# Output projection in seven half-size products instead of eight, on a one-core fp32 hybrid GLA/HGRN2 kernel

**Profiler page.** One profiled execution on the slowest core, in us unless ns is written; L12 is line 12 of the kernel. 1 busy time (PEld: TensorE's weight loads), 2 busy tenths in 40 slices (PEclk: granted clock), 3 DMA queues, 4 the chain that ended last, 5 costly groups with the idle time before them and its releaser, 6 DMA issues.

```text
span 2874.0 us, 38189 instructions
## 1 busy us (share of the span) xinstructions
PE 2841.4 (99%) x14534; PEld 2333.7 (81%) x14534; DVE 1525.2 (53%) x2004; ACT 1274.9 (44%) x1683; POOL 166.4 (6%) x281
## 2 busy tenths in 40 slices
PE   6999999999999999999999999999999999999998
PEld 4888888788887888888888888888888888888887
DVE  6455455644556444564555635546355463645634
ACT  3643336433473334633446433464335633355332
POOL 1010000100001000010000100001000010000100
PEclk9999999999999999999999999999999999999999
DMA  8223442233422443324432243322433224342232
GB/s 322 95 82 119 132 147 89 82 132 129 138 89 81 132 133 133 96 74 138 141 124 92 74 150 128 127 90 73 155 124 128 92 75 156 110 135 88 80 125 73
DMA packets 90205, 336.40 MB, mean 117 GB/s; under 512 B 9936, under 2 KB 10192, under 8 KB 88464
## 3 DMA queue, kind: packets, MB, share of 16 engines
q1 hardware_dynamic: 89744, 333.45, 34.9%
q10 hardware_dynamic: 256, 0.20, 0.0%
HBM read 316.63 MB, written 16.78 MB: 116 GB/s over the span
## 4 chain that ended last, share of the span: by engine, by line
PE 98%; DMA 1%; DVE 0%; ACT 0%; SPq 0%; POOL 0%; issue 0%; POOLq 0%; DVEq 0%; ACTq 0%
PE A L1041 46%; PE F L1052 33%; PE A L1103 12%; PE R L1139 1%; PE F L1166 1%; PE A L1181 1%; PE F L1160 1%; DMA ada_w<-in_ada 1%; PE R L1132 1%; PE R L1166 0%; PE R L1206 0%; PE R L1205 0%; PE R L1181 0%; PE R L988 0%; PE A L999 0%; DVE ada_w L721 0%
## 5 line engine op out<-in xcount | busy, mean ns | idle before, releaser
L676 DVE TENSOR_TENSOR w_lo<-w_raw,w_hi 128x1024 fp32r<-128x1024 f32 (+1 forms) x480 | 588.6, 1226 | 1051.0 <-ACT w_hi L453 1048.6
L453 ACT ACTIVATE w_hi<-w_raw 128x1024 fp32r<-128x1024 f32 (+1 forms) x480 | 507.3, 1057 | 753.3 <-PE A L1041 480.6
L1041 PE MATMUL A<-w_hi,h_hi 128*128 128x512 f32 (+1 forms) x1536 | 582.6, 379 | 0.0
L1041 PE MATMUL A<-w_lo,h_hi 128*128 128x512 f32 (+1 forms) x1536 | 572.9, 373 | 0.0
L1041 PE MATMUL A<-w_hi,h_lo 128*128 128x512 f32 (+1 forms) x1536 | 572.6, 373 | 0.0
L1052 PE MATMUL F<-h_hi,w_hi 128*128 128x512 f32 x1408 | 553.8, 393 | 0.0
L1052 PE MATMUL F<-h_hi,w_lo 128*128 128x512 f32 x1408 | 548.2, 389 | 0.0
L1052 PE MATMUL F<-h_lo,w_hi 128*128 128x512 f32 x1408 | 548.2, 389 | 0.0
L1041 PEld LDWEIGHTS A<-w_hi,h_hi 128*128 128x128 f32 x1536 | 288.3, 188 | 60.8 <-issue 9.0
L1041 PEld LDWEIGHTS A<-w_hi,h_lo 128*128 128x128 f32 x1536 | 288.5, 188 | 51.7
L1041 PEld LDWEIGHTS A<-w_lo,h_hi 128*128 128x128 f32 x1536 | 288.7, 188 | 47.7 <-issue 0.2
(11 more groups left out here) (180 smaller groups left out, 2790.4 us busy)
## 6 DMA issues: line engine op xcount, KB each, us to landing
w_raw<-in_w_stream SPq DMA_DIRECT2D x464, 512.0 KB, 3.5
xy<-in_x SPq DMA_DIRECT2D x8, 2048.0 KB, 8.7
result<-xy SPq DMA_DIRECT2D x32, 512.0 KB, 3.5
xf<-in_xt SPq DMA_DIRECT2D x30, 512.0 KB, 4.2
xn<-in_x SPq DMA_DIRECT2D x28, 512.0 KB, 4.9
ada_w<-in_ada SPq DMA_DIRECT2D x12, 1024.0 KB, 20.0
w_raw<-in_w_stream SPq DMA_DIRECT2D x16, 544.0 KB, 6.0
xy<-in_x SPq DMA_DIRECT2D x4, 512.0 KB, 13.9
```

The source lines that it names most:

```text
L453: AF(w_hi[:, s % RING, 0:n], w_raw[:, s % RAW, 0:n], ACT.Copy).then_inc(w_hi_done.sem, 1)
L676: V.tensor_tensor(w_lo[:, s % RING, 0:n], w_raw[:, s % RAW, 0:n], w_hi[:, s % RING, 0:n].bitcast(fp32), ALU.subtract).then_inc(w_split.sem, 1)
L1041: last = mm(A[t][:, 0:width], src[ia][:, k, t * P:(t + 1) * P], w_[iw][:, s % RING, kk * width:(kk + 1) * width], start=(k == 0 and n == 0 ...
```

**Timings so far.**

| what | value |
|---|---|
| device time, median of 3 | 2875.67 us (2875.24 to 2876.72) |
| profiled execution: its time, its span | 2875.79 us, 2874.0 us |
| mean granted TensorE clock | 0.998 of full |
| TensorE matmul busy | 2841.4 us, 99% |
| weight load busy | 2333.7 us, 81% |
| VectorE busy | 1525.2 us, 53% |
| ScalarE busy | 1274.9 us, 44% |
| GpSimd busy | 166.4 us, 6% |
| DMA | 336.40 MB, mean 117 GB/s |

**Reference program.**

```python
mod = silu(c) @ ada_w + ada_b
shift, scale, gate = split(mod, 3)
h = rms_norm(x, norm_w) * (1 + scale) + shift
p = h @ w_in                                  # 1024 x 4624 columns
gq, gk, gv, gz, glr, hq, hf, hi, hz, mg = split(p)
# two gated linear recurrences read at the end of 64-token chunks give o_g, o_h
g_a, g_b = split(sigmoid(mg + merge_b), 2)
m = g_a * (o_g @ w_up_gla) + g_b * (o_h @ w_up_hgrn)
x = x + gate * (m @ w_out)                    # 4096x1024 @ 1024x1024
return rms_norm(x, final_norm_w)
```

**Modification.** The 512 tokens and the 1,024 features of `m` are cut in halves, and so are both sides of `w_out`. With A for `m` (first index: half of the tokens) and B for the gated weight (gate x w_out), the block is computed in Winograd's form with seven products in place of eight:

S1 = A21 + A22, S2 = S1 - A11, S3 = A11 - A21, S4 = A12 - S2; T1 = B12 - B11, T2 = B22 - T1, T3 = B22 - B12, T4 = B21 - T2.

The products come in the order A11 B11, A12 B21, A22 T4, S1 T1, S2 T2, S4 B22, S3 T3. Each takes two slots of 12 matmuls, so that the projection has 14 slots and the block 66. Three pairs of banks hold running sums; VectorE adds a bank to `x` in the slots of `ADDS`, and in some a bank goes on accumulating after it was read. The weight combinations, with the gate multiplied in, are made once by GpSimd in the first block and stored in HBM (`pieces`). The sums of `m` are made per block, three quarters by GpSimd and one by VectorE, and split by ScalarE and VectorE. Features are visited in the order 0, 4, 1, 5, 2, 6, 3, 7. The gate's part of the modulation moves from before the first block into its slots 1 to 7. The weight load runs four slots ahead, three in the last six slots. The next block's input is normalized at slots 49, 60, 65, 65 (before 49, 51, 53, 56). `x` is loaded in slots 54 and 56 into two buffers, and the stores of a block are issued at slot 3 of the next.

```diff
-SLOTS = OUT0 + 8
+SLOTS = OUT0 + 14
+FEAT = [0, 4, 1, 5, 2, 6, 3, 7]
+PRODUCTS = [("m", 0, 0, 0, True), ("m", 1, 0, 1, True), ("m", 1, 1, 2, True), ("s", 1, 1, 1, True),
+            ("s", 0, 0, 0, False), ("s", 1, 0, 1, False), ("s", 0, 1, 0, False)]
+B11, B21, T4, T1, T2, B22, T3 = 0, 2, 4, 6, 8, 10, 12
+BANK_READ = {3: 2, 4: 4, 5: 8, 6: 10}
+ADDS = {3: [(1, 0, 0, 0, 0), (1, 1, 1, 0, 0)],
+        5: [(0, 0, 0, 0, 1), (0, 1, 1, 0, 2)],
+        6: [(2, 0, 2, 0, 0), (2, 1, 3, 0, 0)],
+        7: [(1, 0, 2, 1, 0), (1, 1, 3, 1, 0)],
+        9: [(0, 0, 0, 1, 0), (0, 1, 1, 1, 0)],
+        11: [(1, 0, 0, 1, 9), (1, 1, 1, 1, 10)],
+        13: [(0, 0, 2, 0, 5), (0, 0, 2, 1, 7), (0, 1, 3, 0, 6), (0, 1, 3, 1, 8)]}
+ROWS_DONE = (11, 12, 14, 16)
-XN_AT = [49, 51, 53, 56]
+X_SCALE_AT = [49, 60, 65, 65]
+H_LOW_AT = [50, 61, 65, 65]
+RAW_AT = [s % RAW if s < 60 else (s - 60) % 3 for s in range(SLOTS)]
-ADA_DVE = [5, 5, 6, 6, 3, 6]
+ADA_DVE = [5, 5, 6, 6, 8, 8]
...
 # SyncE
-                    if s == 38:
-                        sp.wait_ge(slot_done.sem, slot_done.at(b, UP_AT[0] + 1))
-                        sp.dma_start(xy[:, :, :], x[bass.ds(b * T, T), :]
...
+                    if s in (54, 56):
+                        if s == 54:
+                            sp.wait_ge(up_used.sem, up_used.at(b, 8))
+                        for t in (0, 1) if s == 54 else (2, 3):
+                            if s == 56:
+                                sp.wait_ge(s_lo_done.sem, s_lo_done.at(b, t - 1))
+                            sp.dma_start(xy(t), x[bass.ds(b * T + t * P, P), :]).then_inc(xy_in[t // 2].sem, 16)
+                    if s == 3 and not first:
+                        store_out(b, -NT)
...
 # GpSimd, per block and pair of features
+                G(c[:, late], a[:, late], c[:, late], ALU.add).then_inc(m_link.sem, 1)
+                pool.wait_ge(m_link.sem, m_link.at(b, 3 * jp + 1))
+                G(a[:, late], a[:, early], a[:, late], ALU.subtract).then_inc(m_link.sem, 1)
+                pool.wait_ge(m_link.sem, m_link.at(b, 3 * jp + 2))
+                G(a[:, early], c[:, late], a[:, early], ALU.subtract).then_inc(m_link.sem, 1)
+                pool.wait_ge(m_link.sem, m_link.at(b, 3 * jp + 3))
+                G(c[:, early], c[:, early], a[:, early], ALU.subtract).then_inc(s_sum.sem, 1)
...
 # ScalarE
+                    for jp, at in ((0, OUT0 - 1), (1, OUT0 - 1), (2, OUT0), (3, OUT0 + 1)):
+                        if s == at:
+                            s_high(b, jp)
+                    if s == OUT0 + 12:
+                        for t in (0, 1):
+                            y_square(b, t)
...
+                    if s == SLOTS - 1:
+                        for t in (2, 3):
+                            y_square(b, t)
...
 # VectorE
-                    if s in (OUT0 + 3, OUT0 + 7):
...
-                            V.tensor_tensor(y_tmp, A[t][:, :], gate_bc[:, cols_], ALU.mult).then_inc(out_used.sem, 1)
-                            dve.wait_ge(out_used.sem, out_used.at(b, 4 * n + t + 1))
-                            ins = V.tensor_tensor(xy[:, t, cols_], xy[:, t, cols_], y_tmp, ALU.add)
...
+                    for jp, at in ((0, OUT0), (1, OUT0), (2, OUT0 + 1), (3, OUT0 + 2)):
+                        if s == at:
+                            two = slice(2 * jp, 2 * jp + 2)
+                            dve.wait_ge(s_hi_done.sem, s_hi_done.at(b, jp + 1))
+                            V.tensor_tensor(s_lo[:, two, :], m_raw[:, two, :], s_hi[:, two, :].bitcast(fp32),
+                                            ALU.subtract).then_inc(s_lo_done.sem, 1)
+                    if s - OUT0 in ADDS:
...
+                        for pair_, tt, t, half, behind in ADDS[i]:
+                            if behind:
+                                dve.wait_ge(y_add.sem, y_add.at(b, behind))
+                            tile = xy(t)[:, half * 512:half * 512 + 512]
+                            V.tensor_tensor(tile, tile, OUT_BANK[pair_][tt][:, :], ALU.add).then_inc(y_add.sem, 1)
...
 # TensorE
-                    n, part = divmod(s - OUT0, 4)
-                    if n == 0:
-                        pe.wait_ge(m_split.sem, m_split.at(b, 2 * part + 2))
-                        token_major(b, s, part, 4, 2, 512, m_, up_used, (7, 7, 8, 8))
-                    else:
-                        token_major(b, s, part, 4, 2, 512, m_, out_used)
+                    n, q = divmod(s - OUT0, 2)
+                    kind, f, half, pair_, fresh = PRODUCTS[n]
...
+                    if n == 3:
+                        pe.wait_ge(s_lo_done.sem, s_lo_done.at(b, 2 * q + 2))
+                    if n >= 3 and q == 0:
+                        pe.wait_ge(y_add.sem, y_add.at(b, BANK_READ[n]))
+                    src = m_ if kind == "m" else s_
+                    for tt in range(2):
+                        at = half * (T // 2) + tt * P
+                        for kk in range(2):
+                            for n_, (ia, iw) in enumerate(PASSES):
+                                last = mm(OUT_BANK[pair_][tt][:, :], src[ia][:, 2 * (2 * q + kk) + f, at:at + P],
+                                          w_[iw][:, s % RING, kk * 512:(kk + 1) * 512],
+                                          start=(fresh and q == 0 and kk == 0 and n_ == 0),
+                                          stop=(q == 1 and kk == 1 and n_ == 2), skip_group_check=True)
+                    last.then_inc(slot_done.sem, 1)
...
+                    if first and s == 4:
+                        pe.wait_ge(f_copied.sem, f_copied.at(b, 4))
+                    if first and s in (4, 6):
+                        modulation(4 + s // 6)
```

More of the change, by code:

```diff
@@ L50 @@
 XR_AT = 48
-XN_AT = [49, 51, 53, 56]
-assert SLOTS == 60 and SLOTS % RAW == 0 and SLOTS % RING == 0
-ADA_DVE = [5, 5, 6, 6, 3, 6]
-ACT_LINKS, DVE_LINKS = 14, 23
+X_SCALE_AT = [49, 60, 65, 65]
+H_LOW_AT = [50, 61, 65, 65]
+assert SLOTS == 66 and SLOTS % RING == 0
+RAW_AT = [s % RAW if s < 60 else (s - 60) % 3 for s in range(SLOTS)]
+RAW_NTH = [RAW_AT[:s].count(RAW_AT[s]) for s in range(SLOTS)]
+RAW_NEXT = [next(n for n in range(s + 1, 2 * SLOTS) if RAW_AT[n % SLOTS] == RAW_AT[s]) for s in range(SLOTS)]
+ADA_DVE = [5, 5, 6, 6, 8, 8]
+ACT_LINKS, DVE_LINKS = 14, 19
 def slot_width(s):
@@ L257, in build @@
         first_xf_in = [sem(f"first_xf_in{j}") for j in range(4)]
-        ada_in = [[sem(f"ada_in{n}{half}") for half in "ab"] for n in range(4)]
+        ada_in = [[sem(f"ada_in{n}{half}") for half in "ab"] for n in range(6)]
         ada_sum, ada_pe, mod_copied, modT, mod_col, c_ready, mod_ready = (
@@ L331, in _, with store_out, body @@
                 sp.dma_start(wa2[32 * t:32 * t + LR, :], mod_in[:, :]).then_inc(const_in, 16)
-            def body(b, last):
-                for s in range(SLOTS):
-                    if not (last and s + RAW >= SLOTS):
-                        sp.wait_ge(w_split.sem, w_split.at(b, s + 1))
-                        load_w((s + RAW) % SLOTS)
-                    if s == 38:
-                        sp.wait_ge(slot_done.sem, slot_done.at(b, UP_AT[0] + 1))
-                        sp.dma_start(xy[:, :, :], x[bass.ds(b * T, T), :]
-                                     .rearrange("(t p) d -> p t d", p=P)).then_inc(xy_in.sem, 16)
+            def store_out(b, since):
+                for t in range(NT):
+                    sp.wait_ge(y_ready.sem, y_ready.at(b, since + t + 1))
+                    sp.dma_start(out[bass.ds(b * T + (since + t) * P, P), :], xy(t)).then_inc(out_stored.sem, 16)
+            def body(b, last, first=False):
+                for s in range(SLOTS):
+                    if first and s == 0:
+                        sp.wait_ge(ada_pe, 4)
+                        sp.wait_ge(modT, 4)
+                        load_ada(5)
+                    if not (last and RAW_NEXT[s] >= SLOTS):
+                        sp.wait_ge(w_split.sem, w_split.at(b, s + 1))
+                        if RAW_NEXT[s] == OUT0:
+                            sp.wait_ge(pieces_out, PIECES * 16)
+                        load_w(RAW_NEXT[s] % SLOTS)
                     if s in (39, 40) and not last:
@@ L351, in body @@
                         load_pair(b + 1, s - 50)
[L352 to L359, removed]
+                    if s in (54, 64) and not last:
+                        sp.wait_ge(h_split.sem, h_split.at(b + 1, s // 10 - 4))
+                        load_pair(b + 1, s // 10 - 3)
+                    if s in (54, 56):
[7 more added lines that the diff above has]
+                        store_out(b, -NT)
+                if last:
+                    store_out(b, 0)
+            body(0, False, first=True)
+            with sp.Fori(1, NB - 1) as b:
                 body(b, False)
@@ L415, in _, with out_pieces, done, store @@
             PER = 8 + 2 * NT
-            def body(b, last):
+            def out_pieces():
+                G = nc.gpsimd.tensor_tensor
+                steps, stored = [0], [0]
```

(94 more changed lines are left out.)

169 lines of the change are left out of this document (98 added, 71 removed).

**Forecast.** The prediction took TensorE to bound the kernel: 2875.7 - 43.5 - 8 + 3 - 1.5 + 20 = 2845.7 us, set at 2843 us because stalls may partly hide. Range 2830 to 2862 us.

**Outcome.** Change in run time: -0.15%.

The kernel takes 2870.69 us (median of 20 runs, 2867.27 to 2877.17) against 2875.62 us before: ratio 0.9985, 95% interval 0.9978 to 0.9991. It is faster by 0.15%, 4.9 us, where 32.7 us were forecast and the matmuls taken out are worth 43.5 us. So the sign is the one forecast, but the measured change falls into the class "within 0.2%", which had been given a chance of 0.03.

What follows compares the result with a forecast made beforehand.

Steps and rivals of the forecast that it cites:

- 2.5 us a block: In every block, VectorE's added work was to make TensorE wait 2.5 us, 20 us in all.
- The further 2.7 us taken off because stalls might hide: Whole kernel: the terms' sum of 2845.7 us was lowered to 2843 us because stalls may partly hide.
- what bounds, and what is removed: Output projection: TensorE bounds, without gaps; 24 fewer matmuls at 0.2267 us save 5.44 us a block, 43.5 us over eight.
- the start: Before block 0: moving the gate's modulation second half away saves 8 us; the same sums inside block 0 cost 3 us.
- the end: Kernel's tail: it loses four gate products of 0.69 us, of which about 1.5 us lie on the path.
- the wait inside the projection: Middle of the projection: some slots' VectorE work exceeds their 2.72 us, so TensorE should wait about 1 us.
- slot 3: Next block's slot 3: VectorE's split, behind some 15 us of work and due after 16.3 us, misses by 1 to 2 us.

**Why the prediction was right on the direction and wrong on the size.**

**The main cause.** The 24 matmuls fewer a block are worth the forecast 43.5 us, but the crossing from one block to the next became the critical stretch. Between the last product and the weight split of the next block's slot 3, VectorE has some 14 us of work (a weight split, additions, input splits and normalizations). It begins that work 3.3 us after the product, and TensorE reaches that slot after 16.3 us. The jumps of the engines' block loops stand in the same chain. With the loops of TensorE, ScalarE and VectorE written out the kernel took 2864.6 us, and with the normalization cut as well 2839.35 us; TensorE then had no wait at slot 0 or slot 3 and a middle block took 347.7 us instead of 352.3. So 31 us of the gain had been lost, nearly all of it at the crossings: 6 us came back with the loops, and 25 with the length of VectorE's block end and the clock that its waits cost, of which under 2 at the end of the program. This division holds for this order of the two steps.

**The step that failed.** The forecast put VectorE's added work at 2.5 us a block. Blocks 1 to 6 took 352.8 us on average, 1.2 more than before although 5.4 us of matmuls are gone: the added time was 6.7 us a block. Six blocks at 4.2 us more than forecast are 25 us, nearly the whole of the miss (the terms added up to 2845.7 us, 2870.7 were measured). The further 2.7 us taken off because stalls might hide had no row behind them; where the clock fell after a wait, the wait cost more than its length, not less.

**Right: what bounds, and what is removed.** A matmul costs 0.2267 us and the projection of 192 took 43.52 us from its first matmul to the next slot 0 in six of the seven blocks with a successor. (The row of the last block that the forecast read begins 1.1 us after the projection does, which is why it shows 188 matmuls and 42.57 us.) Where nothing made TensorE wait, with the second input pair moved two slots later, the projection took 38.2 to 38.3 us against 38.1 by that price.

**Right: the start.** Forecast 8 us earlier for the first block, measured 9.2 (first matmul at 42.03 instead of 51.19 us). Block 0 itself pays 4.8 us against 3 forecast; 13 of its matmuls ran at the lower clock, which is 13 x 0.2 = 2.6 us.

**Wrong: the end.** The forecast took 1.5 us off the tail for four gate products. The last projection to the end went from 54.0 to 49.8 us, 4.2 us; the last block has no wait inside its projection, so its 24 matmuls fewer account for 5.3 of that (43.7 to 38.4 us). From the end of the last product to the end of the program the time grew from 10.4 to 11.5 us: VectorE now has four additions behind that product, done after 2.6 us, where before one gate product and its addition were done after 1.5. So the term of -1.5 us measured +1.1. Squares, roots and normalizations still follow each other behind them:

```profile
2859.44 2.48 DVE L1013 TENSOR_TENSOR xy<-xy,A 128x512 f32<-128x512 f32 x4 [4.21 <-PE A L1296]
2861.84 2.47 DVE L1141 SCALAR_TENSOR_TENSOR xy<-xy,y_rs,fnw_bc 128x1024 f32<-128x1024 f32 x2
```

**Nearly right: the wait inside the projection.** Forecast about 1 us; the wait for the additions of slot 61 is 0.5 to 0.7 us, and a projection without a jump takes 0.9 to 1.1 us more than its matmuls.

**Right in kind, in size partly by luck: slot 3.** The forecast said that VectorE's split for slot 3 misses its time by 1 to 2 us, from some 15 us of work and late squares and roots. With the three loops written out TensorE waited 1.8 to 2.0 us for it in all seven blocks. But VectorE's additions, input splits and normalizations took 13.2 us (the forecast's own prices add up to 13.8), with only 0.4 us of waiting for a root in them; the miss came from the 3.3 us by which it began late, which the forecast did not have. The mechanism is the one forecast; the price of 2.5 us a block put on it is what failed.

**Wrong: 2.5 us a block.** A middle block was to take 351.55 - 5.44 + 2.5 = 348.6 us; block 4 took 352.3. Three terms were missing.

1. *The jump of a loop.* TensorE stood 2.4 to 2.7 us ahead of slot 0 in the five blocks that it enters by a jump, and in no others; with its loop written out all five waits were gone. On VectorE the first instruction after the jump began 3.05 to 3.18 us after the start of the last one before it, against 1.20 us with its loop written out; in one such stretch the DMA engines were 1% busy. The Trainium skill, Runtime: NRT & Kernel Launch, section Instruction fetch mechanics, says that a taken branch to instructions outside the window held on the engine forces a fetch before execution goes on. The traces agree: a 16 KB packet of an instruction queue starts 2.7 to 2.8 us ahead of TensorE's first matmul after the jump, and with the loop written out no packet lies there. In the kernel before TensorE had the same jump and no gap: its packet started 2.7 to 3.0 us ahead of slot 0 with matmuls running until then. In the changed kernel the packet started only when the last matmul had begun. With the next block's second input pair prepared two slots later, loops kept, TensorE had no wait at slot 64, and the gap at the jump was again zero. So it is most likely that wait, just ahead of the jump, which takes TensorE's lead away. With the DMA engines at a third of that load (29% against 90%) the packet stood just as far ahead, and the wait fell only from 2.6 to 2.1 us. On VectorE the forecast also had no term: the kernel before had four ready normalizations, 4.87 us, queued ahead of the jump, and its next split followed at once; now the last one comes alone after a late root.
2. *The clock after a wait.* Where the granted clock fell to 0.50 it cost 8 to 13 matmuls at 0.43 us, 1.6 to 2.6 us a time. With three loops written out it fell after each of the seven waits of 1.8 to 2.0 us, and blocks 1 to 6 took 351.6 us on average; with the normalization cut and these waits gone they took 347.8. A wait of 2 us thus cost nearly 4 there. It does not always: in the changed kernel the clock stayed up after three of eight waits of 1.5 us or more.
3. *The late start of VectorE's block end.* With three loops written out it began 3.3 us after the last product. ScalarE first finished two squares of the final norm (1.2 us past that product), waited for slot 2's weights (0.9 us; this load runs three slots ahead, not four) and split them (1.1 us). The forecast had no term for it.

What is not accounted for: with neither jumps nor normalization a middle block still takes 1.6 us more than 346.1; 1.0 of that is in the projection, 0.7 in the slots before it, and no run split it further. It was also not tried to remove the normalization with the loops kept.

**Waits hide each other.** With TensorE's loop written out alone the kernel was slower, 2878.9 us against 2870.7: the wait at slot 0 (2.6 us) had given VectorE time, and a wait at slot 3 took its place with 3.9 us. Only with VectorE's jump gone as well did the time fall, to 2864.6 us.

The forecast of 32.7 us was therefore right in sign and more than six times too large. The measured 2870.7 us lies above its range of 2830 to 2862 us, and a gain of 0.15% lies below the 0.2% that had been given a chance of 0.93.

**What to carry to other kernels.**

When a stage gets shorter, list what the helper engines must finish between its last product and the first operand that the next stage lacks, with start-up of that chain and late transfers in it, and compare it with the time that TensorE needs to get there; price a wait of about 2 us at up to double, for the clock. Look for loop jumps at that point on every engine: TensorE's hid where the engine had 2.7 to 3.1 us of matmuls left when its instruction packet started, and showed where a wait stood just ahead of it. Before removing the wait that shows, find the next one in the same crossing, since removing the first alone can make the kernel slower.

**What was not expected of the hardware.**

- A loop's jump on VectorE: 3.05 to 3.18 us from the start of the last instruction to the start of the next, the same with a last instruction of 1.28 us and of 0.25 us, at 1% DMA load. In the runs in which ScalarE's loop is written out, an 8 KB packet of an instruction queue starts 2.0 to 2.1 us ahead of that next instruction.
- On ScalarE the jump leaves 2.5 to 2.8 us of idle time before the table load that follows; in the kernel before it was 1.7 to 2.0 us, and harmless. With the loop written out there is no table load at that place.
- On TensorE it is 2.7 to 2.8 us from the packet to the first matmul, with the DMA engines at 29% and at 90% alike, or nothing visible when that much work still lies ahead.
- The granted clock fell to 0.50 about 1 us after TensorE had resumed from a 2.64 us gap; behind gaps of 2.50 and 2.42 us it fell 0.3 us after, and in the gaps of 3.08 and 2.59 us before TensorE resumed. After a gap of 2.73 us it did not fall.
